# A hybrid decoder step: early value pairs, a reversed last head and a split cut in halves

**Profile.** The page is one execution under the profiler, slowest core; times in us unless marked ns, Lnnn a source line. Parts: engine busy times, 40 slices in busy tenths (PEclk is TensorE's granted clock), DMA queues, the critical chain, the costliest instruction groups (busy, mean ns, idle before and its releaser), DMA issues. The chain is left out here.

```text
span 2409.9 us, 45170 instructions
## 1 busy us (share of the span) xinstructions
PE 2355.8 (98%) x19353; PEld 2232.6 (93%) x19353; DVE 1057.4 (44%) x1322; ACT 853.5 (35%) x1132; POOL 72.0 (3%) x147
## 2 busy tenths in 40 slices
PE   8999999999999999999999999999998999999997
PEld 8999999898988899999999999999886579999997
DVE  3333246554453755333346333246214767333244
ACT  3332225445344434222125222225213746222222
POOL 1000000101011000000000000000000000000000
PEclk9999999999999999999999999999999999999998
DMA  5522222545355222222222222222797922222221
GB/s 177 127 87 89 95 84 86 202 181 203 138 212 182 107 88 88 87 87 89 94 97 88 87 87 90 93 85 101 300 354 290 386 110 87 88 90 101 84 97 49
DMA packets 62312, 317.29 MB, mean 132 GB/s; under 512 B 7690, under 2 KB 7738, under 8 KB 40674
## 3 DMA queue, kind: packets, MB, share of 16 engines
q1 hardware_dynamic: 46226, 260.13, 29.8%
q0 software_dynamic: 15952, 55.22, 7.2%
HBM read 287.37 MB, written 27.95 MB: 131 GB/s over the span
## 5 line engine op out<-in xcount | busy, mean ns | idle before, releaser
L1490 DVE TENSOR_TENSOR WL<-WR,WH 128x2048 fp32r<-128x2048 f32 x184 | 421.7, 2292 | 747.6 <-ACT WH L1052 747.4
L679 PE MATMUL PS<-XH,WH 128*128 128x260 f32 x3456 | 702.3, 284 | 6.8 <-ACT SG L1078 4.3
L679 PE MATMUL PS<-XH,WL 128*128 128x260 f32 x3456 | 696.2, 283 | 0.0
L679 PE MATMUL PS<-XL,WH 128*128 128x260 f32 x3456 | 695.0, 283 | 0.0
L679 PEld LDWEIGHTS PS<-XH,WH 128*128 128x128 f32 x3456 | 533.2, 188 | 19.4 <-issue 17.8
L679 PEld LDWEIGHTS PS<-XH,WL 128*128 128x128 f32 x3456 | 532.6, 188 | 0.0
L679 PEld LDWEIGHTS PS<-XL,WH 128*128 128x128 f32 x3456 | 531.4, 188 | 0.0
L1052 ACT ACTIVATE WH<-WR 128x2048 fp32r<-128x2048 f32 x184 | 351.2, 1909 | 421.0 <-PE PS L679 298.2
L679 PE MATMUL PS<-HH,WH 128*128 128x260 f32 x1344 | 278.8, 284 | 2.5 <-DVE X L1500 2.5
L679 PE MATMUL PS<-HH,WL 128*128 128x260 f32 x1344 | 276.7, 282 | 0.0
L679 PE MATMUL PS<-HL,WH 128*128 128x260 f32 x1344 | 276.3, 282 | 0.0
(11 more groups left out here) (248 smaller groups left out, 2182.6 us busy)
## 6 DMA issues: line engine op xcount, KB each, us to landing
WR<-w_in SPq DMA_DIRECT2D x88, 1024.0 KB, 4.7
WR<-w_out SPq DMA_DIRECT2D x32, 1024.0 KB, 4.8
WR<-w_ret_in SPq DMA_DIRECT2D x24, 1024.0 KB, 4.8
PG<-cache_v SPq DMA_DIRECT2D x34, 512.0 KB, 6.0
SB<-state POOLq DMA_DIRECT2D x32, 512.0 KB, 5.5
state_s<-SB POOLq DMA_DIRECT2D x32, 512.0 KB, 5.1
PG<-cache_kt SPq DMA_DIRECT2D x32, 512.0 KB, 4.9
KPG<-cache_kt SPq DMA_DIRECT2D x32, 512.0 KB, 7.8
```

The source lines that it names most:

```text
L679: mm = pe.matmul(PS[:, base + 2 * c + h, 0:HALF], w[:, r, k, c * P:c * P + P], tile(a, k0 + k, h), start=(first and k == 0 and n == 0), st ...
L1490: dve.tensor_tensor(WL[:, r, :, :], WR[:, r, :, :], WH[:, r, :, :].bitcast(F32), ALU.subtract).then_inc(lo_ready, 1)
```

**Starting point.**

| what | value |
|---|---|
| time, median of 3 runs | 2410.72 us (2409.44 to 2411.77) |
| the profiled execution's own time | 2411.69 us |
| its span in the profile | 2409.9 us |
| TensorE busy (matmul) | 2355.8 us, 98% of the span |
| VectorE busy | 1057.4 us, 44% |
| ScalarE busy | 853.5 us, 35% |
| load of one value page (512 KB), from issue to landing, median | 6.0 us |
| mean granted TensorE clock | 0.994 |
| attention stage, from the last key/value unit's end to the output unit's start | 1848.2 to 1956.15 us |

**Reference program.**

```python
s = jnp.concatenate([q @ k_past, q @ k_new], -1) * scale + bias
s = jnp.where(kpos <= pos, s, -jnp.inf)
a = jax.nn.softmax(s, axis=-1)
w = a[:, :, 0] - lam * a[:, :, 1]
o = w[..., :p] @ v_past + w[..., p:] @ v_new
o = o * lax.rsqrt(jnp.mean(o * o, -1) + LN_EPS) * subln_g * (1 - lambda_init)
return o.reshape(b, t, DIFF_W) @ w_o
```

**Modification.** The first four value pairs are used ahead of step 0 and are loaded into the four places that the keys used; later pairs go one to a step, with none in steps 12, 20 and 28, into four places in turn. The last head takes its row blocks from long to short and multiplies each block with the values in the step after, the last one behind the loop. The split of output unit 1 is cut in two halves: ScalarE does them in steps 1 and 2, VectorE in steps 2 and 3. Pair 7 is now the first in that unit's raw buffer. VectorE's two copies of the last value tokens stand around the first `biased`, and the product with OWN moves into step 0.

```diff
@@ -237,15 +237,26 @@
         COMB_OWN = at("COMB_OWN", [P, PAIRS], F32, o + 768)
         OWN = at("OWN", [P, NH, DEC], F32, o + 1024)
         SQD, RSD = COMB, COMB_OWN
-        V_ORDER = [0, 1, 2, 0, 1, 2] + [(3, 0, 1, 2)[n % 4] for n in range(4 * DEC - 6)]
+
+        V_EARLY = 4
+        V_NONE = (12, 20, 28)
+        V_AT, early = {}, V_EARLY
+        for step in range(NH * TB - 1):
+            if step not in V_NONE:
+                V_AT[step] = early + len(V_AT)
+
+        def v_page(n, a):
+
+            return (K_SLOTS if n in (2, 3) else V_SLOTS)[n % 4][:, a, :]
 
         def v_use(n):
 
-            return DEC + V_ORDER[:n + 1].count(V_ORDER[n])
-
-        def v_uses(s):
-
-            return DEC + V_ORDER.count(s)
+            return DEC + n // 4 + 1
+
+        def head_of(n):
+
+            h, i = n // TB, n % TB
+            return h, i if h < NH - 1 else TB - 1 - i
         end = max(off_sp + 8256 + DV * 4, off_sp + 4928 + D * 4)
         assert end <= nc.sbuf_usable_end, end - nc.sbuf_usable_end
 
...
@@ -478,15 +489,15 @@
                             load_unit(w_kv[b + 2], "kv", b + 2)
                         else:
                             load_unit(w_o[b - 6], "o", b - 6)
-                    load_pair(cache_kt, K_SLOTS, 4 * b + q, q, b)
+                    load_pair(cache_kt, lambda n, a: K_SLOTS[n % 4][:, a, :], 4 * b + q, q, b)
             for n in range(4 * DEC):
-                q = V_ORDER[n]
-                if q >= 2 and v_use(n) == DEC + 1:
+                q = n % 4
+                if n in (6, 7):
 
                     sp.wait_ge(lo_ready, UB["o"] + q)
-                load_pair(cache_v, V_SLOTS, n, q, v_use(n) - 1)
+                load_pair(cache_v, v_page, n, q, v_use(n) - 1)
             for r in range(2):
-                sp.wait_ge(pair_used[2 + r], v_uses(2 + r))
+                sp.wait_ge(pair_used[2 + r], 2 * DEC)
                 load_unit(w_o[2 + r], "o", 2 + r)
             ffn_loads(3)
             for d0, d1 in ((0, 2), (2, 4), (4, 6), (6, 7), (7, 8)):
...
@@ -939,14 +948,13 @@
                     pe.wait_ge(wd_ready, 2)
                 if q == 0:
                     pe.wait_ge(wp_ready, max(b + 1, 2 * b))
-                slot = V_ORDER[n]
-                pe.wait_ge(page_loaded[slot], 32 * v_use(n))
+                pe.wait_ge(page_loaded[q], 32 * v_use(n))
                 for a in range(2):
                     for j in range(4):
                         mm = pe.matmul(PS[32 * j:32 * j + 16, 0, 0:2 * P], WP[:, b % 2, 2 * q + a, j, :],
-                                       V_SLOTS[slot][:, a, 2 * P * j:2 * P * (j + 1)], start=(n + a == 0), stop=True,
+                                       v_page(n, a)[:, 2 * P * j:2 * P * (j + 1)], start=(n + a == 0), stop=True,
                                        skip_group_check=True)
-                mm.then_inc(pair_used[slot], 1)
+                mm.then_inc(pair_used[q], 1)
 
             pe.wait_ge(bias_loaded, 32)
             for g in range(2):
...
@@ -966,12 +974,11 @@
                     v_turned(j - 5)
                 unit(UB["kv"] + j, j % 2, UK, 0, XH, XL, True, True,
                      None if j == 0 else (k_ready, j) if j <= 4 else (vs_ready, j - 4), base=4,
-                     mid=decode_products if j == 7 else None,
-                     inside={k: (lambda n: lambda: v_pair(n))(k - 3) for k in (3, 4, 5)} if j == 7 else None)
+                     mid=decode_products if j == 7 else None)
 
             def scores(n):
 
-                h, qb = n // TB, n % TB
+                h, qb = head_of(n)
                 kw = (qb + 1) * P
                 if n == 0:
                     pe.wait_ge(vs_ready[0], 4)
...
@@ -985,16 +992,21 @@
                                    KTT[m * DH:(m + 1) * DH, h, 0:kw], start=True, stop=True)
                 mm.then_inc(sc_done, 1)
 
+            def value_block(h, q):
+
+                for kb in range(q + 1):
+                    mm = pe.matmul(PS[:, 7, q * P:(q + 1) * P], VTOK[:, kb, h * P:(h + 1) * P],
+                                   WT[:, turned_at(q) + kb * P:turned_at(q) + (kb + 1) * P],
+                                   start=(kb == 0), stop=(kb == q))
+                return mm
+
             def values(h):
 
                 pe.wait_ge(wt_ready, TB * (h + 1))
                 if h:
                     pe.wait_ge(on_sq, h)
                 for q in range(TB):
-                    for kb in range(q + 1):
-                        mm = pe.matmul(PS[:, 7, q * P:(q + 1) * P], VTOK[:, kb, h * P:(h + 1) * P],
-                                       WT[:, turned_at(q) + kb * P:turned_at(q) + (kb + 1) * P],
-                                       start=(kb == 0), stop=(kb == q))
+                    mm = value_block(h, q)
                 mm.then_inc(pv_done, 1)
 
             def squares_sum(h):
@@ -1006,23 +1018,31 @@
                           ).then_inc(on_mm, 1)
 
             v_turned(3, (0,))
+            v_pair(0)
+            scores(0)
             v_turned(3, (1,))
-            scores(0)
+            v_pair(1)
             scores(1)
+            v_pair(2)
+            v_pair(3)
             for n in range(NH * TB):
-                h, qb = n // TB, n % TB
+                i, (h, qb) = n % TB, head_of(n)
                 if n + 2 < NH * TB:
                     scores(n + 2)
-                if n + 3 < 4 * DEC:
-                    v_pair(n + 3)
-                if h and qb == 0:
+                if n in V_AT:
+                    v_pair(V_AT[n])
+                if h and i == 0:
                     values(h - 1)
-                if h and qb == 2:
+                if h and i == 2:
                     squares_sum(h - 1)
                 pe.wait_ge(ww_ready, n + 1)
                 if n:
 
                     pe.wait_ge(wt_ready, n)
+                if h == NH - 1 and i:
+                    if i == 1:
+                        pe.wait_ge(on_sq, NH - 1)
+                    value_block(h, qb + 1)
                 for kb in range(qb + 1):
                     mm = pe.transpose(PS[:, 6, kb * P:(kb + 1) * P], SS[n % 3][:, 0, kb * P:(kb + 1) * P], IDN[:, :])
                 mm.then_inc(wtr_done, 1)
@@ -1030,7 +1050,8 @@
             pe.transpose(PS[:, 0, 256:256 + P], OVR[:, :], IDN[:, :]).then_inc(ov_turned, 1)
             pe.wait_ge(new_step, 2)
             pe.matmul(PS[:, 0, 384:384 + PAIRS], ONES[:, :], SQD[:, :], start=True, stop=True).then_inc(on_mm, 1)
-            values(NH - 1)
+            pe.wait_ge(wt_ready, TB * NH)
+            value_block(NH - 1, 0).then_inc(pv_done, 1)
             pe.wait_ge(mx_ready, 2 * TB * NH)
             pe.wait_ge(og_hi, 4 * RH + NH)
             pe.wait_ge(og_lo, 4 * RH + NH)
...
@@ -1440,24 +1452,33 @@
                 act.wait_ge(rn_mul, 4 * RH + (h + 1 if h < NH - 1 else NH + 1))
                 act.activation(HH[:, h, 0:SEQ], OF[:, h, 0:SEQ], ACT.Copy).then_inc(og_hi, 1)
 
+            def ahead_part(half_u, part):
+
+                act.wait_ge(raw_loaded[1], half_u * 16 + 16)
+                act.wait_ge(half_done, half_u * 4)
+                ks = slice(UK // 2 * part, UK // 2 * (part + 1))
+                a = act.activation(WH[:, 1, ks, :], WR[:, 1, ks, :], ACT.Copy)
+                if part:
+                    a.then_inc(hi_ready, 1)
+
             exps(0)
             for n in range(NH * TB):
-                h, qb = n // TB, n % TB
+                i, (h, qb) = n % TB, head_of(n)
                 if n + 1 < NH * TB:
                     exps(n + 1)
-                if h and qb == 0:
+                if h and i == 0:
                     values_out(h - 1)
-                if h > 1 and qb == 1:
+                if h > 1 and i == 1:
                     if h == 2:
                         act.wait_ge(k_out, 16 * 4)
                     head_hi(h - 2)
-                if h and qb == 3:
+                if h and i == 3:
                     inverse_root(RSN[:, h - 1, 0:SEQ], PS[:, 1, :], h)
                 act.wait_ge(wtr_done, n + 1)
                 act.activation(WT[:, turned_at(qb):turned_at(qb + 1)], PS[:, 6, 0:(qb + 1) * P], ACT.Copy
                                ).then_inc(wt_ready, 1)
-                if n == 0:
-                    ahead((UB["kv"] + 9) // 2, 1)
+                if n in (1, 2):
+                    ahead_part((UB["kv"] + 9) // 2, n - 1)
             head_hi(NH - 2)
             inverse_root(RSD[:, :], PS[:, 0, 384:384 + PAIRS], NH)
             act.wait_ge(rn_mul, 4 * RH + NH)
...
@@ -1961,20 +1982,20 @@
                 dve.wait_ge(comb_ready, 1)
                 dve.tensor_scalar(COMB_OWN[:, :], COMB[:, :], OWN_EXP, None, ALU.mult).then_inc(comb_ready, 1)
 
+            def tokens(n, c):
+
+                dve.wait_ge(dvt_done, 2 * n + c + 1)
+                dve.tensor_copy(VTOK[:, :, (2 * n + c) * P:(2 * n + c + 1) * P],
+                                PS[:, 2 + c, :].rearrange("p (j e) -> p j e", j=TB)).then_inc(dvt_ready, 1)
+
             for n in range(4):
```

(50 more changed lines are left out.)

**After the run.** New time over old: 1.0059, so slower.

The change made the kernel slower: 2424.66 us (2422.63 to 2429.36, 6 runs) against 2410.19 us of the kernel before (2408.51 to 2411.77, 6 runs). The ratio is 1.0059, 95% interval 1.0049 to 1.0069, so 14.5 us were lost, where about 2 us had been forecast.

The account below looks back on a forecast made before the run. TensorE was taken to set the attention stage's time, so only idle time could change; plus 7.1, minus 3.2, plus 0.6, minus 2.6 made about plus 2 us, 2412.5 us, range 2405 to 2419.

Parts of the forecast that it names:

- Two gains that were to pay for it: Attention stage: fewer pairs ahead of the last head's first step, minus 3.2 us; values spread at the end, minus 2.6 us.
- The 4.53 us in which the second turning waits for VectorE: Early attention stage: TensorE's wait during the output unit's split was to go, three value pairs (1.06 us each) filling the gap.
- plus 7.1 us: First attention steps: late split and pair 7's load put the first head's values at 1876.8 us instead of 1869.7 us.
- The 6 us that the forecast went by: First attention steps: from the split's end, estimated at 1866 us, to pair 7, estimated at 1872 us.
- Three pairs fewer: Attention, ahead of the last head's first step: three value pairs fewer are left there, minus 3.2 us.
- longer scores: Attention, the last head's first step: its scores are longer, plus 0.6 us.
- The last head: Attention's end, to the output unit: values spread, scaled heads set the start, about 13.1 us instead of 15.7, minus 2.6 us.
- The slower case that had been named: Whole kernel about 2418 us if pair 7 lands at 1874 us or later, clock stays low, last head gains nothing.
- VectorE's chain: Attention's end: in the slower case, VectorE's chain sets the last head's end, so the last head gains nothing.

**Why the prediction was wrong.**

The forecast was a change within 0.2%, about 2 us slower; 14.5 us were lost. The main cause had been named, but its size was off: the delay that the four early value pairs bring to the steps ahead of it had been put at nothing. Two gains that were to pay for it were smaller, too.

The main cause is that the load of pair 7 waits for the split of the output unit, which the change cut in halves and moved from step 0 to steps 1 to 3. The value pairs are loaded in order by one queue, and pair 7's place is the raw buffer that the split reads. The queue stood 15.3 us, to 1873.0 us, instead of 9.1 us, to 1858.0 us; no load ran from 1866 to 1873 us, and TensorE waited 11.38 us for pair 7. With the split put back in one piece, and nothing else undone, the kernel took 2414.15 us: 10.5 of the 14.5 us came back. With the split kept in halves but pair 7 loaded into another place, 2416.48 us, 8.2 us came back. With the split alone cut in halves in the kernel before, it took 2418.06 us, 6.8 us more than the 2411.29 us of that kernel in the same runs, and showed the like wait, 11.59 us, on the first pair behind the split.

Point by point:

- The 4.53 us in which the second turning waits for VectorE were to go. Right: with the split in halves that wait is gone. It was worth little, since TensorE soon waited for a load instead, and with the pairs in their new order and the split in one piece a turning waited 0.33 us for VectorE, behind a wait of 2.33 us for a pair.
- The split was to end at 1866 us, pair 7 to come at 1872 us and the first head's values at 1876.8 us, plus 7.1 us. This is the step that failed: the mechanism was right, the term was mis-sized. The split ended at 1873.0 us, pair 7 was used at 1879.7 us, the values started at 1885.75 us, 16.0 us later than before, of which 1.3 us had gathered ahead of the changed code. For the halved split by itself the count was good: put alone into the kernel before, it ended at 1864.8 us, the pair behind it was used at 1871.2 us, and the values started at 1875.9 us. What the count left out is what the early pairs do to the steps ahead of it. ScalarE's second half comes behind the turning of step 2, which comes behind pair 6, and that turning started at 1866.25 us instead of 1858.42 us with the split alone halved. Waits for loads and a low clock delayed it. With the first pairs moved behind the last key/value unit, the queue of loads went on only at 1848.3 us, when pair 0 had been used, instead of at 1843.0 us, and pairs 4 to 6 had to be waited for, 2.88, 0.80 and 0.28 us. And TensorE's granted clock was 0.50 from 1857 to 1866 us, and a pair took 1.91 us instead of 1.06 us.
- The time from the split's end to the pair's use had been read from the kernel before as 7.8 us, 1860.96 to 1868.72 us. These times belong to pair 7 there, one behind the pair that waited for the split: pair 6 was used at 1864.96 us, at most 7.0 us after the split's end. The 6 us that the forecast went by was near what came, 6.7 us (6.4 us with the split alone halved).
- Three pairs fewer were to give minus 3.2 us, longer scores plus 0.6 us. Measured from the first to the seventh head's values: minus 1.4 us instead of minus 2.6 us; the seventh head's values wait 0.65 us for ScalarE, whose rows are long at that point now; the rest stays open.
- The last head was to give minus 2.6 us. Measured plus 0.2 us up to the output stage's second unit. The start of the output unit was counted nearly right, 13.7 us behind the seventh head's values for 13.1 us. What the count left out is that TensorE comes to it out of a wait of 2.23 us for the scaled heads: the granted clock was 0.57 over the next 6 us, and the unit took 15.8 us to its successor instead of 13.6 us. In the kernel before the low clock fell on the last values (4.58 us), so it was paid once either way. The reversed head alone, put into the kernel before, took 2411.51 us: no change.
- The slower case that had been named, about 2418 us, asked for pair 7 at 1874 us or later, the low clock behind that wait, and a last head without gain. All three came, and the time was still 6.7 us longer: pair 7 came 5.7 us later than that bound. The third came for another reason than VectorE's chain, which had been named: the output unit did start 2.0 us sooner, but ran 2.2 us longer, at the low clock.

The parts nearly add up. The kernel before with the last head reversed took 0.2 us more (2411.51 against 2411.29 us in those runs); the further step to the changed kernel with its split in one piece, which holds the early pairs and the order of VectorE's copies, 2.6 us more (2414.15 us); the halved split 10.5 us more (2424.66 us): 13.4 us in all before rounding, beside the 14.5 us of the direct comparison, whose runs of the kernel before were 1.1 us faster. By the ratios to the kernel before, 1.0059 and 1.0012, the halved split is worth 11.3 us. It cost 6.8 us with the pairs in their old order, so about 4 us come only from the two together. The 2.6 us were not split further; the waits of 3.20 and 2.33 us for pairs 4 and 5 in that kernel suggest the loads. What made those loads late is open too: besides their later start, GpSimd issued four stores of the prompt's values from 1849.6 us on in the changed kernel, which took 6.4 to 12.3 us to land (5.1 to 7.5 us before), and no run took them away.

**What to carry to other kernels.**

Before work is moved later to fill an engine's idle time, ask which buffer that work frees and which load waits for it: in a queue that issues in order, one late buffer stops every load behind it, and here 4.5 us in which TensorE waited for VectorE became 11.4 us in which it waited for a load. If the work has to move, give the first load behind it another place; that alone brought back 8.2 us. At the end of a stage, count on to the next unit's end and not only to its start: here the unit started 2.0 us sooner, and a lower clock behind the wait at its start took that back.

**What the runs showed of the hardware.**

TensorE's granted clock did not come back while it was mostly busy: from 1857 to 1866 us it was 0.50, the level of 1.2 GHz, with 7.92 of 9.00 us busy, in a stretch of small products with waits of 0.80 and 0.28 us between them; a value pair took 1.91 us there and 1.06 us at 2.4 GHz. The Trainium skill, "TensorE: Matmul & The Clock Gate", section "What's actually happening", knows only these two levels; the durations here agree. The cost comes on top of the waits: from 1855 us to the first head's values five pairs took 1.66 to 1.91 us each, together about 4 us more than at 1.06 us. It does not come with every wait at once: with the split put back in one piece, the pair right behind a wait of 3.20 us took 1.06 us and the next one, behind 2.33 us more, 1.91 us.
